# Unread products on TensorE around the routing and at the experts' end, and two small logit products in halves of the array

## The diff under test

`keep_clock(n, b)` issues n products of the 128 x 128 identity with a 128 x 256 constant into PSUM bank b, whose contents no engine reads; it first waits until the bank's last reader is done. It is called at six places: before and after the second tile's transposes in the routing, behind the router's logits, behind the count, behind the last expert, and behind the return to tokens. `token_logits` replaces the loops that compute the router's and the forget logits: each product with 128 tokens stationary becomes two with 64 tokens, which write the two halves of the output partitions. `finish` takes the two last products of such a pair.

```diff
--- before.py
+++ after.py
@@ -441,6 +441,20 @@
                 m.then_inc(unit_done, 1)
                 unit_full(who, [b], key)
 
+            def keep_clock(n, b):
+
+                free(b)
+                for _ in range(n):
+                    pe.matmul(ps[:, b, 0:S], ident[:, :], causal[:, :], start=True, stop=True)
+
+            def token_logits(o, w, t, n):
+
+                for k in range(KC):
+                    ms = [pe.matmul(o[64 * j:64 * j + 64, t * n:(t + 1) * n],
+                                    hT[:, k, t * P + 64 * j:t * P + 64 * j + 64], w(k), start=k == 0, stop=k == KC - 1)
+                          for j in range(2)]
+                return ms
+
             def rows_tile(s, b, t):
 
                 for k in range(KC):
@@ -475,8 +489,9 @@
 
             def finish(m, who, banks, key):
                 c, sem_ = (for_dve, burst_for_dve) if who == "dve" else (for_act, burst_for_act)
-                c.more()
-                m.then_inc(sem_, 1)
+                for m_ in m if isinstance(m, list) else [m]:
+                    c.more()
+                    m_.then_inc(sem_, 1)
                 full[key] = (banks[0], sem_, c.n)
                 taken_by(who, banks, key)
 
@@ -928,13 +943,14 @@
                 b = next_bank("U")
                 for t in range(T):
                     if t:
+                        keep_clock(5, 1 - b)
                         norm_turn("n21", t)
+                        keep_clock(4, 1 - b)
                     for g in range(2):
                         need(("n21", t, g))
-                    for k in range(KC):
-                        m = pe.matmul(ps[:, b, t * NE:(t + 1) * NE], hT[:, k, t * P:(t + 1) * P],
-                                      col("router", k * NE, NE), start=k == 0, stop=k == KC - 1)
-                finish(m, "dve", [b], "router")
+                    ms = token_logits(ps[:, b, :], lambda k: col("router", k * NE, NE), t, NE)
+                finish(ms, "dve", [b], "router")
+                keep_clock(5, 1 - b)
                 pe.wait_ge(*from_dve.more())
                 b = next_bank("T")
                 o = ps[:, b, 0:T * NE].rearrange("p (t e) -> p t e", t=T)
@@ -946,6 +962,7 @@
                 for t in range(T):
                     m = pe.matmul(ps[:, b, 0:NE], ones[:, :], chosen[:, t, :], start=t == 0, stop=t == T - 1)
                 finish(m, "dve", [b], "count")
+                keep_clock(2, 1 - state["U"] % 2)
                 first_expert("m")
                 pe.wait_ge(most_known, 1)
                 more = pe.value_load(most[0:1, 0:1], min_val=0, max_val=S)
@@ -964,7 +981,9 @@
                 state["U"] = state["T"] = 0
                 for e in range(NE):
                     expert(MAIN[e], None, (token_rows_in[0], 16 * (e + 1)) if e < NE - 1 else None)
+                keep_clock(6, 0)
                 back_to_tokens()
+                keep_clock(6, 4)
 
             def all_taken():
                 for c in took.values():
@@ -1131,10 +1150,8 @@
                 lead_units("nfox", [("act", ("fox", 0, j)) for j in range(2)])
                 b = next_bank("T")
                 for t in range(T):
-                    for k in range(KC):
-                        m = pe.matmul(ps[:, b, t * 16:(t + 1) * 16], hT[:, k, t * P:(t + 1) * P],
-                                      col("foxwf", k * 16, 16), start=k == 0, stop=k == KC - 1)
-                finish(m, "dve", [b], "foxF")
+                    ms = token_logits(ps[:, b, :], lambda k: col("foxwf", k * 16, 16), t, 16)
+                finish(ms, "dve", [b], "foxF")
                 rows_unit("act", ("fox", 0, 3))
                 pe.wait_ge(*from_dve.more())
                 lf = small[:, 64:96].rearrange("p (t h) -> p t h", t=T)
```

## What the kernel has to compute

```python
def _moe(h, router_w, router_b, w1, w3, w2):
    logits = (h @ router_w) + router_b                 # 256 x 8
    top_p, top_i = lax.top_k(jax.nn.softmax(logits), 2)
    top_p = top_p / jnp.sum(top_p, axis=-1, keepdims=True)
    combine = jnp.sum(jax.nn.one_hot(top_i, 8) * top_p[..., None], axis=-2)
    for e in range(8):
        out = out + combine[..., e:e+1] * _swiglu(h, w1[e], w3[e], w2[e])
    return out

def fox_mixer(h, w_in, b_f, q_g, k_g):
    proj = h @ w_in                                    # 1024 -> 4 * 1024 + 16
    ...
    f_logit = proj[..., 4 * 1024:] + b_f               # the last 16 columns
    c = jnp.cumsum(jax.nn.log_sigmoid(f_logit), axis=1)
```

## Where the time went without the edit

| | |
|---|---|
| time, median of 3 runs | 2471.91 us (2471.66 to 2473.4) |
| the profiled execution | 2469.03 us, span 2467.3 us |
| TensorE busy (PE) | 2347.2 us, 95% of the span |
| share of the chain that ended last | PE 89%, DVE 4%, ACT 4%, issue 2% |
| mean granted TensorE clock | 0.976 |
| granted clock, 1081 to 1083 us / 1085 to 1103 us | 1.00 / 0.50 |
| granted clock, 1105 to 1107 us / 1112 to 1116 us | 1.00 / 0.50 |
| granted clock, 1853 to 1860 us / 1862 to 1870 us / 1872 to 1880 us | 1.00 / 0.50 / 1.00 |
| PE waits in the experts (1112 to 1853 us) | 6.9 us for the branch, 5.5 us issue, none for a DMA |

### One profiled run, no edit

How to read it: one execution, slowest core, us unless ns; L and a number is a source line. 1 busy time by engine, 2 the same in 40 slices (tenths; PEclk the granted TensorE clock), 3 DMA queues, 4 the chain that set the end, 5 groups by cost and what they waited for, 6 DMA issues and landing times.

```text
span 2467.3 us, 48431 instructions
## 1 busy us (share of the span) xinstructions
PE 2347.2 (95%) x21484; PEld 1855.3 (75%) x21484; DVE 872.2 (35%) x1837; ACT 475.3 (19%) x871; POOL 26.5 (1%) x62
## 2 busy tenths in 40 slices
PE   7989999899999899979999999999998999999998
PEld 5879776777778777677777777777776876888885
DVE  3566552465433655221101101101113442352453
ACT  1342321100013523020000000000002331232332
POOL 2000000000000000000000000000000000000000
PEclk9999999999999999979999999999998999999999
DMA  8552241776543222358999999999991223333320
GB/s 337 187 205 103 103 152 71 305 310 272 220 140 135 103 103 96 109 205 334 379 385 387 386 386 381 385 390 385 397 381 69 103 103 124 132 131 113 116 86 18
DMA packets 75526, 537.97 MB, mean 218 GB/s; under 512 B 8552, under 2 KB 8560, under 8 KB 11440
## 3 DMA queue, kind: packets, MB, share of 16 engines
q1 hardware_dynamic: 72864, 526.14, 55.5%
q0 software_dynamic: 1360, 4.85, 0.6%
q10 hardware_dynamic: 1088, 3.81, 0.4%
HBM read 529.90 MB, written 4.85 MB: 217 GB/s over the span
## 4 chain that ended last, share of the span: by engine, by line
PE 89%; DVE 4%; ACT 4%; issue 2%; POOL 1%; DMA 0%; DVEq 0%; ACTq 0%; SPq 0%; POOLq 0%
PE ps L878 20%; PE ps L421 17%; PE ps L447 16%; PE ps L897 6%; PE ps L430 6%; PE ps L901 4%; PE ps L713 3%; PE ps L832 3%; PE ps L487 3%; PE ps L737 2%; PE ps L1047 2%; ACT ring L1379 1%; PE ps L1001 1%; PE ps L627 1%; PE ps L1018 1%
## 5 line engine op out<-in xcount | busy, mean ns | idle before, releaser
L878 PEld LDWEIGHTS ps<-hT,ring 128*64 128x64 f32 x11264 | 471.7, 137 | 47.2 <-issue 40.0
L878 PE MATMUL ps<-hT,ring 128*64 128x96 f32 x11264 | 488.8, 248 | 12.6 <-DVEq L2396 6.9
L421 PE MATMUL ps<-ring,hT 128*128 128x256 f32 x2176 | 482.2, 382 | 0.0
L421 PEld LDWEIGHTS ps<-ring,hT 128*128 128x128 f32 x2176 | 413.2, 191 | 58.0 <-issue 2.3
L447 PE MATMUL ps<-ring,hT 128*128 128x256 f32 x1792 | 408.7, 386 | 10.1 <-ACT hT L1379 4.3
L447 PEld LDWEIGHTS ps<-ring,hT 128*128 128x128 f32 x1792 | 341.8, 193 | 61.3 <-DVE hT L1761 7.1
L1379 ACT ACTIVATE RA<-ps 128x192 f32<-128x192 f32 (+2 forms) x159 | 69.9, 440 | 1166.7 <-PE ps L878 613.9
L1755 DVE TENSOR_TENSOR RA<-ps,RA 128x192 f32<-128x192 f32 (+1 forms) x99 | 39.1, 395 | 706.5 <-PE ps L878 619.6
L897 PE MATMUL ps<-ring,RA 128*64 128x512 f32 x704 | 168.7, 596 | 0.2 <-issue 0.2
L430 PE MATMUL ps<-hT,ring 128*128 128x256 f32 (+1 forms) x768 | 156.8, 366 | 10.1 <-DMA ring<-stream 8.0
L430 PEld LDWEIGHTS ps<-hT,ring 128*128 128x128 f32 x768 | 137.7, 194 | 29.1 <-issue 10.7
(11 more groups left out here) (294 smaller groups left out, 1803.1 us busy)
## 6 DMA issues: line engine op xcount, KB each, us to landing
ring<-stream SPq DMA_DIRECT2D x497, 1024.0 KB, 6.9
slots_scratch<-YT ACTq DMA_DIRECT2D x7, 384.0 KB, 8.1
x_rows<-x SPq DMA_DIRECT2D x2, 512.0 KB, 8.4
gates_row<-bgate SPq DMA_DIRECT2D x1, 1024.0 KB, 9.8
QT<-bgate SPq DMA_DIRECT2D x1, 1024.0 KB, 11.8
rows_scratch<-RB ACTq DMA_DIRECT2D x2, 512.0 KB, 5.8
out<-x_rows SPq DMA_DIRECT2D x2, 512.0 KB, 2.6
rowt<-rows SPq DMA_DIRECT2D x1, 460.0 KB, 7.9
```

The lines of the kernel that those rows point to most:

```text
L421: m = pe.matmul(ps[:, b, t * UC:(t + 1) * UC], lhs[:, k, t * P:(t + 1) * P], ring[:, s, k * UC:(k + 1) * UC], start=k == 0, stop=k == KC - 1)
L878: m = pe.matmul(ps[64 * j:64 * (j + 1), b, c * CAP:(c + 1) * CAP], ring[:, s, k * UC + c * P + 64 * j:k * UC + c * P + 64 * (j + 1)], hT[: ...
```

## A guess before measuring

Around the routing TensorE's products and waits lie end to end on the path at clock 0.50, and again behind the experts' end. Terms sum to -10.7 us, less 1 us for risks: 2462 us, range 2457 to 2469, 0.80 faster.

## Timing with the edit

Run time stayed within half a per cent, down by 0.45%.

The kernel takes 2460.04 us (median of 6 runs, 2455.1 to 2462.55) against 2471.78 us before (2466.69 to 2473.4, 6 runs beside them): a ratio of 0.9955, with a 95% interval from 0.9941 to 0.9968, or 8 to 15 us less. The profiled execution took 2456.37 us, span 2454.6 us, mean granted clock 0.983 (0.976 before).

A forecast was written before the change was run, and what follows sets the result against it.

The forecast's parts named there:

- Routing: Routing stretch: if the filler holds the clock, transposes, second tile's router and gather give 1.0 + 1.7 + 2.7 = 5.4 us.
- the halves: Routing: halves of the array were to give another 0.5 us or so.
- The gather's 3.7 us at full clock: Gather in the routing: its 32 records, 6.38 us before, would take 3.7 at the first router tile's 0.116 us per record.
- The unread products fitted their gaps: TensorE's waits: filler costs nothing where it fits, 0.22 us per record; five products take 2.2 us against an idle 2.58.
- the two ahead of the gather: Routing, ahead of the gather: two unread products, 0.9 us against an idle 0.70, overrun by 0.2 us.
- The branch behind the gather: Behind the gather: its 6.9 us wait, beside the ring's refill, may lengthen as it comes earlier; part of 1 us taken off.
- Experts' end: Behind the experts: the transposes give 1.0 us and the first fox tile 10.12 - 7.14 = 3.0 us.
- Forget logits: Forget logits, 3.64 us with no wait around them: as pairs of half loads, about 1 us goes if halves overlap in part.
- The way to the other side: Clock falls all the same; fillers take 0.9 us each, overrun gaps by about 2 us at five places; time about 2480 us.

## Looking back

### Why the prediction was right in sum, and in three terms wrong

The forecast was 2462 us with a range of 2457 to 2469, and 2460.04 us was measured, against 2471.78 before. The main cause of the gain is TensorE's clock. Before, the granted clock was 0.50 from 1083.4 to 1103.9 us, in the routing, where TensorE's short products and their waits lie end to end on the path. With unread products in those waits it stays at 1.00 to the end of the gather, and the way from the first router product to the first expert product takes 24.6 us for 31.2. With the halves of both logits alone that way took 30.6 us, with the unread products alone 26.5, with the router's halves and the unread products 24.5 to 24.6 in three profiles.

This agrees with the Trainium skill's TensorE: Matmul & The Clock Gate (Part 1, What's actually happening): the throttled clock is the state of rest, and activity lifts it. The trace shows both of its levels, 0.50 and 1.00 of 2.4 GHz. Being busy by the profile did not always hold it, as the forget logits below show.

- Routing, forecast at 5.4 us and 0.5 for the halves: measured 6.6. By rows the transposes gave 0.9 us, the second tile's router 2.45 (3.55 to 1.10), the gather 2.6 (6.38 to 3.81). The narrow products of the positions, which the forecast left out, gave 0.6: on the chain of waits they take 1.46 us before and 0.85 after. The gather's 3.7 us at full clock had been priced for 96 moving columns by records with 8, without a row that allows it; it came out near, at 3.81.
- The unread products fitted their gaps, as forecast, at 0.24 us per record where 0.22 was reckoned; even the two ahead of the gather cost nothing. Their overrun had been priced from TensorE's idle 0.70 us, but the gather waits for VectorE's steps that start from the position product: about 1.5 us from its end to the gather, before and after.
- The branch behind the gather was forecast as a risk, with 1 us off for it. Its wait stayed at 6.9 us, although it came earlier, with the ring's refill beside it (DMA share 1.01).
- Experts' end, from the last expert product to the second fox tile, forecast at 4.0 us: 1.56 between the two profiles. This step failed in one half and came out small in the other. The transposes ran 0.9 us shorter and gave nothing, since they are not on the chain there. The chain of waits before the change, at this place, goes through ScalarE's squares and VectorE's rows of the second tile to hT:

```profile
1861.74 1.16 ACT RB L1379 x2
...
1863.52 0.76 DVE RB L1759
...
1864.30 0.70 DVE hT L1755
...
1865.03 0.70 DVE hT L1755
...
1865.82 10.12 PE ps L447 x32
```

  L487, the transposes, is not among these steps. From the last expert product to the first fox product it is 12.89 us before and 12.89 after. And the clock still fell in the profiled execution: TensorE waits another 1.98 us behind the transposes, the clock was 0.50 from 1859 to 1862 us, and the first fox tile took 8.57 us for 10.12, not 7.14. How much the products give there varies: in three other kernels with the same products and the same open gap the tile took 7.14 us and the stage 22.1, while in two others without these products the clock fell already in the return to tokens (5.40 us for 3.70) and the stage took 25.3 and 26.7 us. By one profile of each kernel that is 1.6 to 4.6 us, so the forecast 4.0 lies within it, with the transposes wrongly counted in.
- Forget logits, forecast at about 1 us: 3.2 were measured in their stage. In halves they took 2.04 us for 3.64. The other 1.7 us is a mechanism that the forecast missed: with the full-width logits the clock fell for the unit of weights behind them, which took 8.84 us for 7.17. That happened although PE was busy in every microsecond ahead of the fall. The kernel before, by stretches of one microsecond, with PE's busy time behind the length and the clock third from the end:

```profile
1887.00:1888.00 1.00, 1.00 (x12) 1.00 (x11) 0.97 (x2) 0.00 (x0) 0.00 (x0) 1.00 0.84 336
1888.00:1889.00 1.00, 1.00 (x9) 0.97 (x9) 0.93 (x3) 0.00 (x0) 0.00 (x0) 0.96 1.03 434
1889.00:1890.00 1.00, 1.00 (x3) 0.73 (x3) 0.75 (x4) 0.79 (x3) 0.00 (x0) 0.50 0.42 164
```

  The forget logits in halves, put alone into the kernel before, took 4.4 us off the whole time (ratio 0.9982, 0.9972 to 0.9992) with that unit at 7.17 us. In all three profiles with full-width logits the unit was slow (8.6 to 9.8 us), in all five with halves it took 7.17. Whether the shorter stretch or the form of the products keeps the clock, no run here separates.

That a pair of halves takes less than one full product, 2.04 us for 3.64 at the same clock, agrees with the Trainium skill's TensorEngine Tiling (Array Packing), Key Properties: different tiles of the array can load their stationary operands and multiply in parallel.

So the sum came out right in part by luck: two terms that were too small, the routing (6.6 us for 5.9) and the forget logits (3.2 for 1), made up for one that was too large in the profile, the experts' end (1.56 for 4.0). The way to the other side, unread products at half clock overrunning their gaps, was seen once in small: without the five products ahead of the second tile's transposes, the four behind them took 3.49 us in a gap of about 2.1, and the routing 26.7 us. The clock came back by them, and the cost in the routing was not 2 us at each place but 2.1 in all.

What stays open: with the halves alone the kernel was 0.9967 of the time before (0.9954 to 0.9980), about 8 us, of which the stages that they touch explain 3.8 in the profile. The rest lies in the experts and behind the first fox transposes. From those transposes to the end four of the eight kernels' profiles take about 562.5 us and the other four about 560.9; in three of the slower four the clock fell right behind those transposes, and no run here ties that to the change. With the unread products alone the kernel was 0.9966 (0.9954 to 0.9979), so the two parts measured apart add up to more than the change as a whole (0.9955), and how the whole time divides between them is not shown.

### What to carry to other kernels

Where TensorE takes turns with other engines, look at the granted clock of the stretch before at its instructions: here products that nobody reads, sized to the waits they fill, took 4.7 us off the routing by its clock, with no work taken out. The clock also fell behind a run of products with few moving columns although PE was busy throughout, and the next stage paid 1.7 us, so price the stage behind such a run too. And before a shorter row is counted as gain, find it in the chain of waits: here 0.9 us of transposes counted in the routing and not at all at the experts' end.

### What the runs showed of the hardware that was not expected

- The clock fell at products that keep TensorE busy by the profile: within or right behind the 3.64 to 4.36 us of full-width products with 16 moving columns in three profiles of three, and, with the unread products alone, behind the second tile's full-width router of 8 columns (0.78 and then 0.50 in two microseconds with PE at 1.00), though not behind the first tile's. With the forget logits in halves, 2.04 us, the unit behind them kept it in five of five.
- The clock came back during the unread products at half clock: in the routing without the first five, it rose to 1.00 at 1092 us, behind the transposes and four of the unread products, which ran at 0.50; in the kernel before it rose at 1103.9 us, within the gather.
